# Residual projections with the weight rounding ahead of the norm work, and four smaller moves of order

**Profiler page.** The page is one execution under the profiler, slowest core; times in us unless marked ns, Lnnn a source line. Parts: engine busy times, 40 slices in busy tenths (PEclk is TensorE's granted clock), DMA queues, the critical chain, the costliest instruction groups (busy, mean ns, idle before and its releaser), DMA issues. The chain is left out here.

```text
span 2704.8 us, 40762 instructions
## 1 busy us (share of the span) xinstructions
PE 2235.9 (83%) x16006; PEld 1848.8 (68%) x16006; DVE 1675.6 (62%) x3189; ACT 992.9 (37%) x1899; POOL 561.5 (21%) x553
## 2 busy tenths in 40 slices
PE   7966688776676766666899989999999695897998
PEld 7966687752222322222699986999999684786998
DVE  6676555565555565654566756766766737766666
ACT  4551333443232322222444425443543443003433
POOL 0000000385666666666200000000000002000000
PEclk8978889897897888889999986999999896998999
DMA  5530243498999999999355540455455432001553
GB/s 189 172 94 2 78 143 100 132 348 339 364 367 354 362 365 345 360 361 386 134 187 185 177 141 1 133 182 183 150 184 182 126 105 66 3 3 55 172 187 117
DMA packets 140317, 509.43 MB, mean 188 GB/s; under 512 B 15968, under 2 KB 16608, under 8 KB 139744
## 3 DMA queue, kind: packets, MB, share of 16 engines
q1 hardware_dynamic: 66400, 238.36, 28.0%
q0 software_dynamic: 73728, 268.47, 25.9%
HBM read 505.72 MB, written 1.05 MB: 187 GB/s over the span
## 5 line engine op out<-in xcount | busy, mean ns | idle before, releaser
L1586 PE MATMUL ps<-v_rows,subkeys 128*128 128x512 f32 x1024 | 514.9, 661 | 230.9 <-issue 116.4
L216 PE MATMUL ps<-moving_high,weights_high 128*128 128x256 f32 x2224 | 638.4, 287 | 36.6 <-DVE moving_low L1281 13.5
L190 DVE TENSOR_TENSOR weights_low<-weights,weights_high 128x1024 fp32r<-128x1024 f32 x419 | 513.6, 1228 | 235.1 <-ACT weights_high L182 231.0
L182 ACT ACTIVATE weights_high<-weights 128x1024 fp32r<-128x1024 f32 x436 | 459.5, 1058 | 522.2 <-PE ps L218 389.9
L217 PE MATMUL ps<-moving_low,weights_high 128*128 128x256 f32 x2224 | 633.3, 285 | 0.0
L218 PE MATMUL ps<-moving_high,weights_low 128*128 128x256 f32 x2224 | 633.3, 285 | 0.0
L1586 PEld LDWEIGHTS ps<-v_rows,subkeys 128*128 128x128 f32 x1024 | 211.6, 213 | 532.8 <-issue 532.8
L216 PEld LDWEIGHTS ps<-moving_high,weights_high 128*128 128x128 f32 x2224 | 430.8, 194 | 41.0 <-issue 40.4
L1746 DVE CUSTOM_DVE_ANT_0 u_rows<-u_rows,ps 128x1024 f32<-128x1024 f32 x256 | 306.6, 1219 | 218.8 <-DMA u_rows<-in_peer_u,experts 175.9
L217 PEld LDWEIGHTS ps<-moving_low,weights_high 128*128 128x128 f32 x2224 | 430.7, 194 | 0.5
L218 PEld LDWEIGHTS ps<-moving_high,weights_low 128*128 128x128 f32 x2224 | 430.6, 194 | 0.0
(11 more groups left out here) (538 smaller groups left out, 3292.5 us busy)
## 6 DMA issues: line engine op xcount, KB each, us to landing
weights<-in_l_ffn SPq DMA_DIRECT2D x264, 512.0 KB, 4.0
weights<-in_w_in SPq DMA_DIRECT2D x44, 512.0 KB, 4.5
weights<-in_l_in SPq DMA_DIRECT2D x24, 512.0 KB, 3.6
weights<-in_l_rkv SPq DMA_DIRECT2D x24, 512.0 KB, 3.8
weights<-in_w_ckv SPq DMA_DIRECT2D x16, 512.0 KB, 3.5
weights<-in_w_pq SPq DMA_DIRECT2D x16, 512.0 KB, 3.4
weights<-in_w_up_pair SPq DMA_DIRECT2D x8, 512.0 KB, 3.5
weights<-in_w_mix_out SPq DMA_DIRECT2D x8, 512.0 KB, 3.5
```

Source lines behind the costliest of these rows:

```text
L182: act.activation(self.high[:, c % SPLIT, :], self.raw[:, c % RING, :], ACT.Copy)\
L190: v.tensor_tensor(self.low[:, c % SPLIT, :], self.raw[:, c % RING, :], self.high[:, c % SPLIT, :].bitcast(F32), ALU.subtract).then_inc(sel ...
L216: pe.matmul(out, lhs.high, rhs.high, start=start, stop=False)
L1586: last = pe.matmul(k.ps[:, 2 * tb + half, :], diagonal[:, i % DIAGONALS, :], v_rows[:, i % V_RING, 512 * half:512 * half + 512], start=i < ...
```

**Starting point.**

- time, median of 3 runs: 2710.15 us (2706.79 to 2710.3)
- the profiled execution's own time: 2706.99 us
- its span: 2704.8 us
- mean granted clock of TensorE: 0.905
- TensorE (PE) busy: 2235.9 us, 83%
- VectorE (DVE) busy: 1675.6 us, 62%
- ScalarE (ACT) busy: 992.9 us, 37%
- GpSimd (POOL) busy: 561.5 us, 21%

**Task.**

```python
def first_block(x, mem, g_mix, w_in, ..., g_peer, w_pq, peer_subkeys, peer_u, peer_v, g_final):
    for l in range(DEPTH):                       # DEPTH = 1
        x = x + token_mixer(rmsnorm(x, g_mix[l]), w_in[l], ...)          # ends in merged @ w_mix_out
        x = x + memory_cross_attention(rmsnorm(x, g_cross[l]), rmsnorm(mem, g_mem[l]),
                                       w_cq[l], w_ckv[l], w_co[l])       # ends in o @ w_co
        x = x + peer(rmsnorm(x, g_peer[l]), w_pq[l], peer_subkeys[l], peer_u[l], peer_v[l])
    return rmsnorm(x, g_final)

def rmsnorm(x, g):
    xf = x.astype(jnp.float32)
    y = xf * lax.rsqrt(jnp.mean(xf * xf, axis=-1, keepdims=True) + EPS)
    return (y * g.astype(jnp.float32)).astype(x.dtype)
```

**Patch.**

- `project_residual`: ScalarE rounds the next weight chunk before it turns to the tile's norm work, and squares before it makes the high part. VectorE adds tile i into x, then does the sum of squares and the low part of tile i-1, then splits the next weight chunk.
- `load_and_norm`: x is loaded from ScalarE's queue and the ones from SyncE's. VectorE adds the eight tiles of squares, so TensorE needs one matmul for the sum in place of eight; 5 filler matmuls stand before it and 6 behind it.
- `project_in`: the matmuls for beta and decay are spread over four output tiles. The squares of the memory are made two tiles earlier, its sum, scale and tiles three tiles later.
- `peer_experts`: TensorE waits for the subkeys before the first scores, behind the second tile's matmuls, in place of behind the first tile's.

```diff
--- before.py
+++ after.py
@@ -289,8 +289,6 @@
         with k.nc.Block() as block:
             @block.sync
             def _(sp):
-                for q in range(4):
-                    sp.dma_start(k.x[:, 2 * q:2 * q + 2, :], k.dram["x"][:, 2 * q:2 * q + 2, :]).then_inc(S[f"x_loaded{q}"], 16)
                 sp.dma_start(k.consts[:, 0:2, :], k.dram["consts"][:, 0:2, :]).then_inc(S["ones_loaded"], 16)
                 sp.dma_start(k.consts[:, MISC, :], k.dram["consts"][:, MISC, :]).then_inc(S["misc_loaded"], 16)
                 sp.dma_start(k.columns[:, :], k.dram["columns"]).then_inc(S["columns_loaded"], 16)
@@ -301,6 +299,8 @@
 
             @block.scalar
             def _(act):
+                for q in range(4):
+                    act.dma_start(k.x[:, 2 * q:2 * q + 2, :], k.dram["x"][:, 2 * q:2 * q + 2, :]).then_inc(S[f"x_loaded{q}"], 16)
                 for q in range(4):
                     act.wait_ge(S[f"x_loaded{q}"], 16)
                     act.activation(squares[:, 2 * q:2 * q + 2, :], k.x[:, 2 * q:2 * q + 2, :], ACT.Square)\
@@ -316,13 +316,21 @@
             @block.tensor
             def _(pe):
                 pe.wait_ge(S["ones_loaded"], 16)
-                for t in range(KT):
-                    pe.wait_ge(S["squares_ready"], t // 2 + 1)
-                    last = pe.matmul(k.ps[:, 7, 0:T], k.const("ones"), squares[:, t, :], start=t == 0, stop=t == KT - 1)
-                last.then_inc(S["sum_ready"], 1)
+                keep_warm(k, pe, 5, 0)
+                pe.wait_ge(S["added"], 1)
+                pe.matmul(k.ps[:, 7, 0:T], k.const("ones"), squares[:, 0, :], start=True, stop=True)\
+                  .then_inc(S["sum_ready"], 1)
+                keep_warm(k, pe, 6, 0)
 
             @block.vector
             def _(v):
+                own = Steps(v, S["vector_steps"])
+                for q in range(1, 4):
+                    v.wait_ge(S["squares_ready"], q + 1)
+                    own.settle()
+                    own.did(v.tensor_tensor(squares[:, 0:2, :], squares[:, 0:2, :], squares[:, 2 * q:2 * q + 2, :], ALU.add))
+                own.settle()
+                v.tensor_tensor(squares[:, 0, :], squares[:, 0, :], squares[:, 1, :], ALU.add).then_inc(S["added"], 1)
                 v.wait_ge(S["root_ready"], 1)
                 v.reciprocal(k.late_scale[:, :], root[:, :])
                 k.w.split_low(v, -1)
@@ -454,14 +462,14 @@
             def _(act):
                 act.activation(table_load[:, :], k.const("ones")[:, 0:1], ACT.Sqrt)
                 for i in range(KT):
+                    if i < KT - 1:
+                        k.w.round_high(act, first + i + 1)
                     act.wait_ge(S["x_ready"], i + 1)
+                    act.activation(squares[:, i, :], k.x[:, i, :], ACT.Square).then_inc(S["squares_ready"], 1)
                     act.activation(after.high[:, i, :], k.x[:, i, :], ACT.Copy, scale=k.column(gain, i))\
                        .then_inc(S["high_ready"], 1)
-                    act.activation(squares[:, i, :], k.x[:, i, :], ACT.Square).then_inc(S["squares_ready"], 1)
                     if tokens is not None:
                         act.activation(tokens[:, i, :], k.x[:, i, :], ACT.Copy, scale=k.column(gain, i))
-                    if i < KT - 1:
-                        k.w.round_high(act, first + i + 1)
                 act.wait_ge(S["sums_ready"], 1)
                 act.activation(root[:, :], k.ps[:, 4, 0:TB], ACT.Sqrt, bias=k.eps(), scale=1.0 / D)\
                    .then_inc(S["root_ready"], 1)
@@ -484,14 +492,8 @@
             @block.vector
             def _(v):
                 own = Steps(v, S["vector_steps"])
-                for i in range(KT):
-                    v.wait_ge(k.w.used, first + i + 1)
-                    v.tensor_tensor(k.x[:, i, :], k.x[:, i, :], k.ps[:, i % 4, 0:T], ALU.add).then_inc(S["x_ready"], 1)
-                    if i < KT - 1:
-                        k.w.split_low(v, first + i + 1)
-                    v.wait_ge(S["high_ready"], i + 1)
-                    v.scalar_tensor_tensor(after.low[:, i, :], k.x[:, i, :], k.column(gain, i),
-                                           after.high[:, i, :].bitcast(F32), ALU.mult, ALU.subtract)
+
+                def behind(i):
                     if 0 < i < KT - 1:
                         v.wait_ge(S["squares_ready"], i + 1)
                         own.settle()
@@ -500,6 +502,18 @@
                             own.did(ins)
                         else:
                             ins.then_inc(S["most_added"], 1)
+                    v.wait_ge(S["high_ready"], i + 1)
+                    v.scalar_tensor_tensor(after.low[:, i, :], k.x[:, i, :], k.column(gain, i),
+                                           after.high[:, i, :].bitcast(F32), ALU.mult, ALU.subtract)
+
+                for i in range(KT):
+                    v.wait_ge(k.w.used, first + i + 1)
+                    v.tensor_tensor(k.x[:, i, :], k.x[:, i, :], k.ps[:, i % 4, 0:T], ALU.add).then_inc(S["x_ready"], 1)
+                    if i:
+                        behind(i - 1)
+                    if i < KT - 1:
+                        k.w.split_low(v, first + i + 1)
+                behind(KT - 1)
                 v.wait_ge(S["root_ready"], 1)
                 v.reciprocal(k.token_scale[:, :], root[:, :])
 
@@ -585,10 +599,11 @@
     S, stale = k.stage()
     first = k.w.taken
     CONV, QK, COPIED, Z, ALL = 12, 20, 24, 28, 44
-    BA_BEFORE = 4
+    BA_BEFORE, BA_CHUNKS = 4, 4
+    BA_LAST = BA_BEFORE + BA_CHUNKS - 1
     SUMS_AFTER = 30
-    MEM_SQUARES, MEM_SUM, MEM_SCALE, MEM_TILES = 6, 10, 11, 12
-    MEM_ROUND, MEM_REST = {13: 0, 15: 1, 17: 2, 19: 3}, {14: 0, 16: 1, 18: 2, 20: 3}
+    MEM_SQUARES, MEM_SUM, MEM_SCALE, MEM_TILES = 4, 13, 14, 15
+    MEM_ROUND, MEM_REST = {16: 0, 18: 1, 20: 2, 22: 3}, {17: 0, 19: 1, 21: 2, 23: 3}
     mem_scale = m["mem_scale"]
     y, sq = m["qkv"], m["squares"]
     ring = lambda i: i if i < QK else i - (COPIED - QK)
@@ -617,13 +632,14 @@
                     pe.wait_ge(S["mem_added"], 3)
                     pe.matmul(k.ps[:, 7, 0:T], k.const("ones"), sq[:, 0, :], start=True, stop=True)\
                       .then_inc(S["mem_sum"], 1)
-                if i == BA_BEFORE:
+                if BA_BEFORE <= i <= BA_LAST:
                     pe.wait_ge(S["small_loaded"], 32)
-                    for tb in range(TB):
-                        for t in range(KT):
-                            last = pe.matmul(k.ps[:, 6, 8 * tb:8 * tb + 8], k.xn[:, t, P * tb:P * tb + P],
-                                             m["w_ba"][:, t, :], start=t == 0, stop=t == KT - 1)
-                    last.then_inc(S["ba_ready"], 1)
+                    tb, half = (i - BA_BEFORE) // 2, (i - BA_BEFORE) % 2
+                    for t in range(4 * half, 4 * half + 4):
+                        last = pe.matmul(k.ps[:, 6, 8 * tb:8 * tb + 8], k.xn[:, t, P * tb:P * tb + P],
+                                         m["w_ba"][:, t, :], start=t == 0, stop=t == KT - 1)
+                    if i == BA_LAST:
+                        last.then_inc(S["ba_ready"], 1)
                 if QK <= i < COPIED:
                     token_chunk(k, pe, m["parts"], i - QK, 4 * P)
                     continue
@@ -770,7 +786,7 @@
                     pair = slice(2 * q, 2 * q + 2)
                     act.wait_ge(S["mem_normed"], 2 * q + 2)
                     act.activation(mem_parts.high[:, pair, :], mem[:, pair, :], ACT.Copy).then_inc(S["mem_high"], 1)
-                if i == BA_BEFORE + 1:
+                if i == BA_LAST + 1:
                     act.wait_ge(S["small_loaded"], 32)
                     act.activation(m["rows"][:, 0:4], m["rows"][:, 0:4], ACT.Exp)
                     act.wait_ge(S["minus_abs"], 1)
@@ -1553,9 +1569,9 @@
                 if n >= 2:
                     pe.wait_ge(S["queries_out"], n - 1)
                 feature_tiles(k, pe, n % 2, parts, k.w.arrived(pe))
-                if n == 0:
+                if n == 1:
                     pe.wait_ge(S["keys_loaded"], 16)
-                else:
+                if n:
                     key_scores(n - 1)
                 if n == 2:
                     for i in range(4):
```

**After the run.** Faster: a run takes 1.2% less time than it did.

The kernel after took 2675.87 us (median of 4 runs, 2672.04 to 2683.36), beside 2709.44 us before (median of 4, 2706.79 to 2710.3). The ratio is 0.9881, 95% interval 0.9858 to 0.9904: 33.6 us less by the medians. The profiled run after was the longest of its four (2683.36 us, span 2681.6 us).

What follows compares the result with a forecast made beforehand. The loop between VectorE and ScalarE was taken to set the pace in the residual projections. Savings of 21, 5, 4, 2.0 and 2 us sum to 34 us, giving 2676 us, between 2662 and 2692.

Steps and rivals of the forecast that it cites:

- The main step: Residual projections: rounding first, low part and sum one tile late cut VectorE's tile from 4.12 to about 2.5 us.
- a tile of TensorE at 2.7 us: Residual projections: TensorE's 24 multiplications per tile take about 2.7 us at full clock, above VectorE's 2.5 us.
- The forecast of the wait: Residual projections: TensorE's 22.4 us wait for the last squares shrinks to about 0.8 us per stage, 21 us less.
- The faster tail: End of both residual projections: sums and fillers run at full clock instead of half, about 2.5 us each, 5 us.
- The subkeys: Expert stage: the 2.8 us wait falls behind the second tile, whose multiplications also start warm, 4 us less.
- The input projection: Input projection: the 2.0 us wait for the memory's sum goes, as it is asked for three tiles later.
- Loading: Loading: one multiplication left of eight, against two new VectorE additions and x sharing transfer engines with weights, 2 us less.
- What the forecast feared: Loading: x lands several microseconds later beside the weights; with gathers taking back the rest, about 2708 us would be left.
- nothing later took the gain back: Behind the projections: no later wait absorbs the 34 us, as VectorE stands idle until the first scores come.

**Why the prediction held, and which of its terms did not.**

The forecast was 2676 us, from a sum of 34 us; measured were 2675.87 us and 33.6 us by the medians, with an interval from 26.0 to 38.5 us. The main step was right, several terms were mis-sized, and their errors cancelled. So the agreement within a microsecond is luck.

**The main cause: the rounding of the next weights was queued on ScalarE behind each tile's norm work.** The forecast read this from the residual projections' timeline: additions into x 4.12 us apart in the first of them (4.52 in the second), 1.83 us of it VectorE's wait for the rounding, while TensorE needs 2.8 us for a tile. TensorE then waited 22.4 us in the two stages for the last squares. With only the rounding moved ahead on ScalarE, VectorE's wait fell to 0.56 us, additions came 2.84 us apart, the two stages took 21.0 us less from the first addition to the token scale, and the kernel took 23.8 us less (ratio 0.9921, 0.9905 to 0.9938). With VectorE's order alone changed, additions came 3.39 and 3.79 us apart, the two stages took 9.5 us less and the kernel 10.7 us less. With both, and ScalarE's square ahead of its high part, the two stages took 22.4 us less and TensorE's wait was 2.1 us. So the other moves add only 1.4 us to the first in these stages; the gains do not add, since TensorE's pace is the floor for all.

**The forecast put a tile of TensorE at 2.7 us; it is 2.81.** Its row of 28 multiplications in 3 us makes 2.6 us for 24, and the additions came 2.81 and 2.88 us apart once TensorE set the pace. VectorE's own work for a tile, 2.5 us, stayed under it, so the step held.

**The forecast of the wait, 21 us less, was right within a microsecond:** 22.4 fell to 2.1, 20.3 us.

**The faster tail was too large: 5 us were forecast for the sums and the fillers at the end of both stages, run at the full clock.** By the trace the sums at the end of a stage took 1.02 us in place of 1.84, and the fillers 2.96 and 3.65 in place of 3.76: 0.8 us from the sums of each stage, and 0.8 and 0.1 from the fillers, 2.5 us in all. The failing step was to take the clock as kept once the wait was short. It reads 0.91 from 342 to 344 us and 0.50 from 344 to 346, behind a wait of 1.05 us and the sums of one column each, while the fillers ran. Whether the wait or the narrow sums brought it down was not tested.

**The subkeys, whose wait was moved behind the second tile of queries: 4 us forecast, 4.8 measured** (second token scale to the first top-8 search 16.2 to 11.4 us; 11.3 us also where the residual projections were left as before). The load is issued as late against the stage as before and lands after 5.6 us, but the second tile's multiplications now run while it is on its way. Before, the clock read 0.80 and 0.63 from 509 to 515 us behind the wait of 2.8 us, and with the wait gone it stayed at 1.00.

**The input projection, 2.0 us forecast, gave 5.2, the largest miss.** The kernel with everything but the residual projections gave 6.3; the two differ ahead of the moved parts, and counted from ScalarE's copy of the stage's fourth output tile both gained 5.7. The forecast priced TensorE's wait for the memory's sum and nothing else. Two things were left out. One: in the kernel before, the clock read 0.50 in the 61 to 63 us window right behind that wait; with only the memory's work moved the stretch shrank by 3.7 us for a wait of 2.0. Two: the spreading of the 32 narrow multiplications for beta and decay was given no price, and it was worth 3.2 us alone: behind their block of 3.6 us the clock read 0.50 from 41 to 43 us, and spread out it stayed at 1.00. The two gains overlap, as either removes the wait: 3.2 and 3.7 make 5.2 together. What else keeps the spreading alone at 3.2, with both falls and the wait gone, is open. The slow stretch behind the wait has the form that the Trainium skill, "TensorE: Matmul & The Clock Gate", section "HAM oscillation — how this bites in real kernels", describes for waits of about 3 to 5 us for a transfer: the multiplications behind the wait start at the lower clock, and their slow stretch is counted beside the wait. Here the trace shows it behind a wait of only 2.0 us, at 0.50.

**Loading, 2 us forecast, gave 1.1 in these two traces and can't be told from nothing.** The root started between 12.6 and 15.6 us in the six traced kernels with the old loading, and at 12.6 and 13.1 us in the two with the new. What the forecast feared is there: x lands later beside the weights, its last pair of tiles 7.8 us behind its issue in place of 4.8 to 6.8, so the last squares begin at 10.0 us in place of 7.26. The seven multiplications saved and the added wait for x and for VectorE's sum nearly cancel. The forecast had two readings wrong here. VectorE has four new additions and not two, of which two stand behind the last squares. And the eight multiplications were taken to run at half clock, but the granted clock reads 1.00 from 7 to 14 us; they still took 6.1 us there, and why is open.

**That nothing later took the gain back, as forecast, holds as far as the runs can show:** 34.3 us at the first search, 33.4 us at the end of the expert stage, although the page shows 328 to 383 GB/s of gathers there. In the pair of profiled executions 10 us were lost behind that, in stages the diff does not touch, with a lower granted clock. The profile of the kernel with the residual projections alone gained 11.9 us more in the unchanged expert stage, 24.7 us at the first search and 36.6 us at its end, and lost 3.2 us behind it. Such is the spread of single executions. The medians put the whole at 33.6 us, and their interval leaves room for a few microseconds either way.

The sum against the measured parts: residual projections 26 forecast, about 23 measured (22.4 us and what the fillers gave); subkeys 4 and 4.8; input projection 2 and 5.2; loading 2 and about 1. Too much by 4 and too little by 4.

**What to carry to other kernels.**

Where an engine serves both the stream that feeds the next tiles and the work on the tile just done, the feeding goes first in its queue: what the others wait for must not hang on this tile's result. Read the loop's period against TensorE's own time for a tile first: moves that both shorten the loop (21.0 and 9.5 us alone, 22.4 together) don't add once that floor is reached. Price a wait of TensorE with the stretch behind it at the lower clock, and look at the clock behind blocks of narrow multiplications too, where the engine reads as fully busy.

**What the runs showed of the hardware that was not expected.**

- TensorE's clock fell behind a stretch in which the engine was busy all the time: 32 multiplications of 8 columns in 3.6 us from 35.0 us, then 0.69 in the window from 39 to 41 us and 0.50 in that from 41 to 43 (1.2 GHz). Spread over four tiles of wide multiplications, the same 32 left it at 1.00.
- The fillers at the end of a residual projection, 256 columns each, did not hold the clock behind a wait of 1.05 us and the one-column sums: 0.50 from 344 to 346 us although PE was busy 1.76 of the 2 us.
- A wait of 2.0 us inside dense work was enough for a fall to 0.50 behind it, and cost 3.7 us in all.
- The start is the least repeatable of the early stretches: with unchanged code the first root began anywhere from 12.6 to 15.6 us, along with the landing of x and of the ones. From the fourth tile of the input projection to the first scaled score unchanged code took 134.8 to 134.9 us in four traces.
